# Mixing weights and gate parts made on ScalarE, a later first owner and an earlier dot for its partner, in a product-key retrieval layer on eight cores

**Profile.** The page is one execution under the profiler, slowest core; times in us unless marked ns, Lnnn a source line. Parts: engine busy times, 40 slices in busy tenths (PEclk is TensorE's granted clock), DMA queues, the critical chain, the costliest instruction groups (busy, mean ns, idle before and its releaser), DMA issues.

```text
span 432.6 us, 5719 instructions; the slowest of 8 cores (422.2 to 432.6 us)
## 1 busy us (share of the span) xinstructions
PE 328.1 (76%) x2299; PEld 163.8 (38%) x2299; DVE 228.8 (53%) x521; ACT 68.3 (16%) x180; POOL 57.5 (13%) x44
## 2 busy tenths in 40 slices
PE   2999999999978899954856767577577586567545
PEld 1344444444334654221323556443243232233213
DVE  4433000000541401030293599889999999899674
ACT  2532000000412300000030324011111111111111
POOL 1000000000000000000023000104152251334500
PEclk9999999999969757986776588957886977966568
DMA  8999999999999999999999999794999999999960
GB/s 230 329 340 343 335 346 336 348 317 334 342 342 341 345 346 333 311 342 344 344 342 350 342 342 342 240 314 167 297 330 351 348 336 340 345 340 345 344 239 32
DMA packets 16251, 137.73 MB, mean 318 GB/s; under 512 B 2243, under 2 KB 2627, under 8 KB 4427
## 3 DMA queue, kind: packets, MB, share of 16 engines
q1 hardware_dynamic: 10832, 75.77, 52.0%
q0 software_dynamic: 5056, 61.21, 41.5%
q10 hardware_dynamic: 336, 0.37, 0.4%
HBM read 142.99 MB, written 0.26 MB: 331 GB/s over the span
## 4 chain that ended last, share of the span: by engine, by line
PE 44%; DMA 29%; issue 14%; DVE 12%; ACT 2%; DVEq 0%; ACTq 0%; POOLq 0%
DMA ring<-in_w_pq 15%; DMA ring<-in_peer_uv,rows 12%; PE psum L496 7%; PE psum L488 7%; PE psum L455 4%; PE psum L478 3%; PE psum L655 3%; DVE ring L1338 2%; PE psum L539 2%; PE psum L513 2%; PE psum L767 2%; DVE ring L1352 2%; DMA square<-in_rows 1%; PE psum L829 1%; PE psum L669 1%
## 5 line engine op out<-in xcount | busy, mean ns | idle before, releaser
L415 POOL DMA_INDIRECT ring<-in_peer_uv,rows x30 | 45.5, 1515 | 338.0 <-DVE rows L1299 217.5
L1338 DVE SCALAR_TENSOR_TENSOR ring<-ring,keep,rows_sb 128x2048 f32<-128x2048 f32 x24 | 56.3, 2349 | 8.6 <-DMA ring<-in_peer_uv,rows 8.6
L829 PE MATMUL psum<-ring,hT 128*32 128x384 f32 x248 | 34.3, 633 | 28.4 <-DVE hT L1435 19.3
L1352 DVE SCALAR_TENSOR_TENSOR ring<-ring,psum 128x2048 f32<-128x2048 f32 x24 | 54.9, 2289 | 1.1 <-PE psum L805 1.1
L722 PE MATMUL psum<-ring,qpT 128*32 128x256 f32 x256 | 24.9, 532 | 19.7 <-DMA ring<-in_w_pq 19.2
L1168 DVE COPY qp<-psum 128x512 f32<-128x512 f32 x1 | 0.7, 692 | 70.6 <-PE psum L513 70.6
L496 PE MATMUL psum<-ring,hT 128*128 128x512 f32 x64 | 34.9, 626 | 0.0
L488 PE MATMUL psum<-ring,hT 128*64 128x512 f32 x128 | 30.6, 623 | 0.0
L805 PE MATMUL psum<-rows_sb,ckv 32*128 32x512 f32 x96 | 19.2, 879 | 9.7 <-DVE ring L1352 9.3
L989 ACT ACTIVATE acted<-dot 128x2 f32<-128x2 f32 (+1 forms) x32 | 6.6, 205 | 102.1 <-DVE ring L1352 85.5
L722 PEld LDWEIGHTS psum<-ring,qpT 128*32 128x32 f32 x256 | 8.8, 141 | 34.5 <-DMA ring<-in_w_pq 26.9
(11 more groups left out here) (303 smaller groups left out, 484.5 us busy)
## 6 DMA issues: line engine op xcount, KB each, us to landing
ring<-in_w_ch SPq DMA_DIRECT2D x16, 1024.0 KB, 21.4
ring<-in_w_wo SPq DMA_DIRECT2D x16, 1024.0 KB, 26.1
ring<-in_w_pq SPq DMA_DIRECT2D x16, 1024.0 KB, 31.7
ring<-in_w_b SPq DMA_DIRECT2D x8, 1024.0 KB, 19.3
ring<-in_w_kvq SPq DMA_DIRECT2D x8, 960.0 KB, 19.7
ring<-in_w_uq SPq DMA_DIRECT2D x3, 768.0 KB, 15.5
ring<-in_x_all SPq DMA_DIRECT2D x2, 1024.0 KB, 9.7
ring<-in_w_uk SPq DMA_DIRECT2D x2, 1024.0 KB, 13.1
```

The costliest lines, as they stand in the source:

```text
L415: pool.indirect_dma_start(o, None, source, bass.IndirectOffsetOnAxis(ap=index, axis=0), bounds_check=pieces * N_KEYS * N_KEYS - 1, oob_is_ ...
L829: mm(out_most[rows_of(j), :], mixing[:, g, :], v_part(g, j, 0, 3), start=False, stop=False)
L1338: ins = nc.vector.scalar_tensor_tensor(out=spare_slot if owner else slot("u", g), in0=slot("u", g), scalar=1.0 if g < KEPT else keep[:, g: ...
L1352: nc.vector.scalar_tensor_tensor(out=slot("u", g), in0=slot("u", g), scalar=1.0, in1=partner_h1, op0=ALU.mult, op1=ALU.mult, accum_out=dot ...
```

**Old kernel.**

- median of 3 runs: 433.37 us (430.71 to 436.39)
- the profiled execution, its own time: 434.4 us
- its span on the slowest core (core 5): 432.6 us
- spans of the 8 cores: 422.2 to 432.6 us
- mean granted TensorE clock, core 5: 0.820
- PE, DVE, ACT, POOL busy: 76%, 53%, 16%, 13% of the span
- moved by the transfer engines: 137.73 MB, mean 318 GB/s

**Reference program.**

```python
def block(xb):
    q = (xb @ w_query).reshape(PEER_BLOCK, PEER_HEADS, 2, D_HALF)
    s = jnp.einsum('thcd,ckd->thck', q, sub_keys).astype(jnp.float32)
    top_s, top_i = lax.top_k(s, PEER_TOPK)
    cand = top_s[:, :, 0, :, None] + top_s[:, :, 1, None, :]
    cand = cand.reshape(PEER_BLOCK, PEER_HEADS, PEER_TOPK * PEER_TOPK)
    best_s, best_c = lax.top_k(cand, PEER_TOPK)
    ...
    idx = i1 * N_KEYS + i2
    g = jax.nn.softmax(best_s, axis=-1)
    u = expert_u[idx]
    a = jax.nn.gelu(jnp.einsum('thkd,td->thk', u, xb).astype(jnp.float32), approximate=False)
    w = (g * a).astype(xb.dtype)
    return jnp.einsum('thk,thkd->td', w, expert_v[idx])
```

**Change tried.**

1. `KEPT` goes from 8 to 9 and `FIRST_OWNER` from 3 to 4: tile 8 is always fetched whole, tile 3 is no owner, 28 entries are looked up instead of 29, and 23 tiles own instead of 24.
2. The mixing matrices are no longer prepared by VectorE (`weigh_picks`). VectorE only inverts the gate sum; ScalarE scales the gates (`scale_gate`), and in `mix` makes one weight a partition and scales `same_token` by it.
3. The gate parts are made by ScalarE in four instructions ahead of `mix(1)`, and TensorE turns the gate table ahead of the lookups. The lookups use five banks, run in one piece, and `mix_rows(2)` follows them.
4. Token rows are made and turned for the first owner (with the first four made) before the others. `weigh(3)` stands before the first owner, whose partner dot is formed into the spare slot before its own dot. `mix_rows(3)` stands behind the first spread.

```diff
-KEPT, FIRST_OWNER, LAST_OWNER = 8, 3, 26
+KEPT, FIRST_OWNER, LAST_OWNER = 9, 4, 26
...
-TOKEN_GROUPS = -(-N_OWNERS // 4)
+TURNS = ((0, 1), (1, 4)) + tuple((i, min(i + 4, N_OWNERS)) for i in range(4, N_OWNERS, 4))
...
-LOOKUP_BANKS = 6
+LOOKUP_BANKS = (2, 4, 5, 6, 7)
...
             mix_rows(1)
+            pe.wait_ge(sc_copied, 2)
+            pe.wait_ge(token_gates_parted, J)
+            mm(ps[3][:, :P], same_token, gate_parts.rearrange("p g j -> p (g j)"), start=True, stop=True
+               ).then_inc(token_gates_turned, 1)
             pe.wait_ge(table_copied, 1)
-            pe.wait_ge(sc_copied, 2)
             pe.wait_ge(key1T_copied, N_GROUPS)
-            for i in range(10):
+            for i in range(N_ENTRIES):
                 look_up(i)
             mix_rows(2)
-            for i in range(10, N_ENTRIES):
-                look_up(i)
-
+
+            pe.wait_ge(lookup_read, N_ENTRIES)
             turn_token_rows(0)
-            pe.wait_ge(lookup_read, N_ENTRIES)
-            pe.wait_ge(token_gates_parted, 1)
-            mm(ps[3][:, :P], same_token, gate_parts.rearrange("p g j -> p (g j)"), start=True, stop=True
-               ).then_inc(token_gates_turned, 1)
+            spread_partner_h1(0)
+            mix_rows(3)
             pe.wait_ge(token_gates_copied, 1)
-            spread_partner_h1(0)
+            turn_gates(0)
+            turn_token_rows(1)
             for g in range(OWNERS[0], LATE[0]):
                 mix_rows(g)
...
+            def scale_gate(batch):
+                tiles = slice(batch * TOPK, (batch + 1) * TOPK)
+                act.wait_ge(gate_inverted, batch + 1)
+                nc.scalar.activation(gate[:, tiles], gate[:, tiles], ACT.Copy, scale=gsum[:, 2:3]).then_inc(gated, 1)
+                act.wait_ge(gated, batch + 1)
+
...
-                if g % TOPK == 0:
-                    act.wait_ge(gated, g // TOPK + 1)
-                nc.scalar.activation(mixing[:, g, :], mixing[:, g, :], ACT.Copy, scale=acted[:, g, 0:1]
+                nc.scalar.activation(weight[:, g:g + 1], acted[:, g, 0:1], ACT.Copy, scale=gate[:, g:g + 1]
+                                     ).then_inc(weighted, 1)
+                act.wait_ge(weighted, g + 1)
+                nc.scalar.activation(mixing[:, g, :], same_token[:, 0:T], ACT.Copy, scale=weight[:, g:g + 1]
                                      ).then_inc(mixing_ready, 1)
...
+            scale_gate(1)
+            for j in range(J):
+                nc.scalar.activation(gate_parts[:, :, j], gate[:, :], ACT.Copy,
+                                     scale=EARLY.cut(early, "block_mask")[:, j:j + 1]).then_inc(token_gates_parted, 1)
             mix(1)
-            mix(2)
...
-            weigh_picks(1)
-            shape = [P, TILES, J]
-            dve.wait_ge(gated, BATCHES)
-            tt(gate_parts, gate[:, :].unsqueeze(2).to_broadcast(shape),
-               EARLY.cut(early, "block_mask").unsqueeze(1).to_broadcast(shape), ALU.mult).then_inc(token_gates_parted, 1)
-
-
+
+            make_token_rows(0, 4)
+            weigh(3)
+
+
+            g = OWNERS[0]
+            wait_gathered(dve, g)
+            weigh_for_partner(g, spare_slot, partner_read)
+            make_token_rows(4, N_OWNERS)
             step(ts(keep[:, skippable], skipped[:, skippable], -1.0, 1.0, ALU.mult, ALU.add))
+            dve.wait_ge(partner_read, 1)
+            nc.vector.scalar_tensor_tensor(out=slot("u", g), in0=slot("u", g), scalar=1.0, in1=h1_rows, op0=ALU.mult,
+                                           op1=ALU.mult, accum_out=dot[:, g, 0:1]).then_inc(used["u"], 1)
+            pick_gate(g)
```

More of the change, by code:

```diff
@@ L786, in v_part, with turn_token_rows @@
                 return slot("v", g).rearrange("p (q j n) -> p j q n", q=4, j=J)[:, j, lo:lo + n]
[L788 to L793, removed]
+            def turn_token_rows(turn):
+                pe.wait_ge(token_rows_ready, 1 if turn < 2 else 2)
+                if turn:
+                    pe.wait_ge(token_rowsT_copied, turn)
+                for i in range(*TURNS[turn]):
                     for j in range(J):
@@ L799, in spread_partner_h1 @@
             def spread_partner_h1(i):
-                pe.wait_ge(token_rowsT_copied, i // 4 + 1)
-                if i:
+                if i == 1:
+                    pe.wait_ge(partner_read, 1)
+                elif i:
                     pe.wait_ge(used["u"], OWNERS[i - 1] + 1)
+                pe.wait_ge(token_rowsT_copied, 1 + next(n for n, turn in enumerate(TURNS) if i < turn[1]))
                 for j in range(J):
@@ L984, in _ @@
             softmax_gate(0)
+            scale_gate(0)
             def mix(g):
@@ L1016, in _, with copy_token_rows @@
             nc.scalar.copy(table, ps[2][:, 0:N_KEYS]).then_inc(table_copied, 1)
+            scale_gate(1)
+            for j in range(J):
+                nc.scalar.activation(gate_parts[:, :, j], gate[:, :], ACT.Copy,
+                                     scale=EARLY.cut(early, "block_mask")[:, j:j + 1]).then_inc(token_gates_parted, 1)
             mix(1)
-            mix(2)
[L1021 to L1026, removed]
             act.wait_ge(token_gates_turned, 1)
             nc.scalar.copy(token_gates, ps[3][:, 0:P]).then_inc(token_gates_copied, 1)
+            mix(2)
+            def copy_token_rows(turn):
+                lo, hi = TURNS[turn]
+                act.wait_ge(token_rows_turned, turn + 1)
+                at = slice(lo % 4 * P, (lo % 4 + hi - lo) * P)
+                nc.scalar.copy(wide_places[lo // 4][:, at], ps[2][:, at]).then_inc(token_rowsT_copied, 1)
+            copy_token_rows(0)
+            mix(3)
+            copy_token_rows(1)
             for g in range(OWNERS[0], TILES):
@@ L1031, in _ @@
                 i = g - OWNERS[0]
-                if i % 4 == 1 and i // 4 + 1 < TOKEN_GROUPS:
-                    copy_token_rows(i // 4 + 1)
+                if i % 4 == 1 and i // 4 + 2 < len(TURNS):
+                    copy_token_rows(i // 4 + 2)
             deviation(5, 3)
@@ L1299, in pick, with invert_gate_sum @@
                     nc.vector.tensor_copy(rows[:, 0:KEPT], row_f[:, 0:KEPT]).then_inc(rows_ready, 1)
-            def weigh_picks(batch):
-                tiles = slice(batch * TOPK, (batch + 1) * TOPK)
+            def invert_gate_sum(batch):
                 dve.wait_ge(gate_exped, batch + 1)
[L1304 to L1309, removed]
+                if batch:
+                    dve.wait_ge(gated, batch)
+                nc.vector.reciprocal(gsum[:, 2:3], gsum[:, 1:2]).then_inc(gate_inverted, 1)
             def make_keys(n):
@@ L1320, in _ @@
             pick(0)
-            weigh_picks(0)
+            invert_gate_sum(0)
             dve.wait_ge(count_ready, 1)
@@ L1360, in weigh_for_partner, with join_rows @@
                     op0=ALU.is_equal, op1=ALU.mult, accum_out=partner_gate[:, g:g + 1]).then_inc(partner_gated, 1)
+            def join_rows(g):
+                i = OWNERS.index(g)
+                dve.wait_ge(mixing_ready, g + 1)
+                dve.wait_ge(partner_weighted, i + 1)
+                nc.vector.scalar_tensor_tensor(out=mixing[:, g, :], in0=token_rows[:, i, :],
+                                               scalar=partner_weight[:, g:g + 1], in1=mixing[:, g, :], op0=ALU.mult,
+                                               op1=ALU.add).then_inc(mixing_joined, 1)
             dve.wait_ge(h1_copied, J)
@@ L1366, in _ @@
                 make_keys(n)
+            invert_gate_sum(1)
             weigh(1)
@@ L1428, in _ @@
             ts(late_rows[:, 5:6], row_f[:, LATE[1]:TILES], 8.0, 7.0, ALU.mult, ALU.add).then_inc(rows_ready, 1)
-            dve.wait_ge(token_rows_ready, 1)
-            for g in range(OWNERS[0], TILES):
+            dve.wait_ge(token_rows_ready, 2)
+            join_rows(g)
+            for g in range(OWNERS[1], TILES):
                 weigh(g)
[L1432 to L1435, removed]
-                        scalar=partner_weight[:, g - 1:g], in1=mixing[:, g - 1, :], op0=ALU.mult, op1=ALU.add
-                        ).then_inc(mixing_joined, 1)
+                if g - 1 in OWNERS[1:]:
+                    join_rows(g - 1)
                 if g in OWNERS:
-                    weigh_for_partner(g)
+                    weigh_for_partner(g, slot("u", g), used["u"])
+                    pick_gate(g)
             dve.wait_ge(most_done, 1)
```

37 lines of the change are left out of this document (21 added, 16 removed).

**Predicted.** Gathered bytes were taken to bound the program's tail, with 8.9 us of transfer hole in front. 434.4 - (8.9 - 3.6) + 1.2 + 0.2 = 430.5, less 1.0 for the median: 429.5 us, range 425.5 to 434.5.

**After the run.** New time over old: 0.9894, so faster.

The changed kernel takes 429.12 us (median of 20 runs) against 433.5 for the kernel before in the same job; the ratio is 0.9894 with a 95% interval of 0.9865 to 0.9922, a gain of 3.4 to 5.9 us. The ratio and its interval leave out the executions in which a die ran at a lower clock (2 of 20 before, 6 of 20 after, these at 440.1 to 444.4 us). The forecast was 429.5.

What follows compares the result with a forecast made beforehand.

Steps and rivals of the forecast that it cites:

- The hole: Core 5's transfers, 276 to 300 us: idle time falls from 8.9 us to 3.6 (0 to 4.8).
- Tile 8: Its gather waits only for tile 1's matmuls, is issued near 268.5 instead of 277.76, and follows tile 7 without a gap.
- Tile 9: Its gather is issued at 278.4 after the second row list; the delay is hidden with 2.1 us to spare.
- Work put before the lookups: ScalarE and TensorE ahead of the lookups: first lookup from 266.2 to 268.2, second row list +0.6 us (0.3 to 1.0).
- The rival of that step: Lookups wait for ScalarE: each microsecond beyond 2.0 delays tiles 10 on one for one; gain gone at 3.9 more; chance 0.07.
- Tile 10: Gather issued at 286.2 instead of 293.99, over at 290.3 after VectorE's second cut and own dot; gap 3.1 us.
- Tile 12: Gather needs join 5 at 298.0, is issued at 299.4 to 300.2; gap 0 or 1.7 us, taken as 0.5.
- Bytes: Gather queue: 26 rows more are fetched, 0.43 MB, +1.2 us at 342 GB/s.
- Tail: Chain behind the last landing: the extra ScalarE instruction of mix stands on it once, +0.2 us.
- The loop: VectorE's waits for gathers shrink from 8.6 us to about 7.5; ScalarE's later mixing_ready stays covered; transfers stay the bound.

Runs made afterwards that it cites:

- experiment 2: The kernel before with KEPT at 9 alone (tile 8 sure, FIRST_OWNER still 3): 439.25 us, ratio 0.9995.
- experiment 4: The kernel before with KEPT 9 and FIRST_OWNER 4, tile 3's matmuls behind the first spread, nothing moved to ScalarE: 433.55 us, ratio 0.9865.
- experiment 5: The changed kernel run again unaltered, on another chip than the first result: 435.39 us, ratio 0.9909 to the kernel before.
- experiment 6: The kernel before with KEPT 9 and FIRST_OWNER 4, nothing moved to ScalarE, run a second time beside the changed kernel: 434.39 us, ratio 0.9872.
- experiment 3: The changed kernel with every row of all 32 tiles fetched, none skipped: 446.05 us, ratio 1.0138 to the kernel before.
- experiment 7: The changed kernel with 3 instead of 6 warming matmuls: 433.82 us, ratio 0.9868 to the kernel before.
- experiment 11: The changed kernel with the first owner's own dot ahead of its partner dot: 436.09 us, ratio 0.9877 to the kernel before.
- experiment 9: The changed kernel with the second batch's gate scaling, gate parts and gate table turn behind the lookups again: 432.67 us, ratio 0.9809 to the kernel before.
- experiment 10: The changed kernel with the gate table behind the lookups again and 3 instead of 6 warming matmuls: 430.87 us, ratio 0.9786 to the kernel before.
- experiment 12: The changed kernel with gate table behind the lookups, 3 warming matmuls and the first owner's own dot first: 432.51 us, ratio 0.9831 to the kernel before.
- experiment 8: The changed kernel with twelve further scalings on ScalarE ahead of the gate parts: 438.96 us, ratio 0.9977 to the kernel before.

**Why the prediction was right, and where not.**

- **The hole.** Forecast: 8.9 us on core 5, 3.6 left. The hole was the right place (experiments 2 and 4 move the time as they move it), but of what was left the size was off: 0.4 on the slowest core of the profile, 1.2 as a mean over cores. That 0.4 is luck of this execution: in experiment 5 the same kernel leaves 6.4 on its slowest core and 2.2 as a mean. Of the 8.9 before, part was that core's own: the mean was 5.8. So the net removal, forecast 5.3, was 4.6 as a mean over the cores.
- **Tile 8.** Issue forecast near 268.5, seen at 265.55, and no idle engine from 276 to 282. Right; but experiment 2 shows that it gains nothing by itself.
- **Tile 9.** Forecast: issued at +26.3, released by the row list. It left at +28.8 behind the matmuls of tile 2, which now stand behind the lookups; the prediction had reckoned with the list alone.
- **Work put before the lookups.** This term was sized too small. Forecast: 2.0 us for the first lookup, +0.6 for the row list. On the profiled core it was 3.9 and 2.3. ScalarE's five instructions were sized rightly (1.36 us, and 0.3 for the sixth). Left out was what a longer idle of TensorE does: tile 1's matmuls at the half clock, 0.9 us more. The gate table took 0.6, not 0.4. The keys and their copy were also nearly 1 us later by the same clock before any of it (ScalarE's copy of the table at +11.8 against +10.9), which no part of the change explains. Medians over the eight cores show how much one profile says: the list comes at 24.8 to 26.6 with the old order (the kernel before, experiments 2, 4 and 6) and at 27.0 to 27.8 with the new one (the changed kernel, experiments 3, 5, 7 and 11), 1.6 us later as a mean of the runs; the first lookup is 2.5 later. Taking the gate work back (experiments 9, 10, 12) gives 24.7 to 26.0 for the list.
- **The rival of that step.** Its mechanism is real, one for one (experiment 8), and it was met in part: the change likely gave back here some of what its owners won (experiment 9).
- **Tile 10.** Forecast: issued at +34.1, over at +38.2, as it would wait out the cut of token rows and the own dot. It started at +36.1, late with the row list, and was over at +37.5. The gap of 3.1 us taken for it did not appear.
- **Tile 12.** Forecast near +48, seen +52.0. Taken gap 0.5. The join of tile 5, forecast at +45.9, came at +47.5, late with the list. The prediction then gave 1.4 to 2.2 us from it to the issue; it took 4.6, since the next turn of token rows stands before the matmuls of tile 5, and both ran at the half clock:

```profile
294.80 1.94 PE L797 MATMUL psum<-early,qpT 128*32 128x128 f32 x32
296.51 1.51 PE L837 MATMUL psum<-ring,hT 128*32 128x384 f32 x8
```

In experiment 5 this is where much of the idle time is (0.59 of transfer share in 308 to 316 us on the slowest core).
- **Bytes.** Forecast 0.43 MB more, found 0.22 on core 5 and 0.22 to 0.33 on all, 17 rows and not 26. That is 0.8 us at 342 GB/s, and at the price of experiment 3 (some 10 us for 5.43 MB) the term of 1.2 us is rather 0.5.
- **Tail.** Forecast +0.2, found +0.8: 0.3 from ScalarE, the rest from the warming matmuls at a lower clock. How much of that rest belongs to the change is not shown: they take 3.5 to 4.5 us over the cores before, 3.7 to 5.0 after and 3.4 to 4.9 in experiment 5, where the whole distance is 11.09.
- **The loop.** The join waits for ScalarE once, for the first owner (0.58 us); in the loop no join does. VectorE's waits for gathers are 7.3 us, forecast 7.5. Right.

With the terms as measured the gain is 4.6 - 0.5 - 0.8 = 3.3 us as a mean over the cores, where 3.9 was forecast and 4.6 (3.4 to 5.9) measured. The metric is the slowest core, and there is more to win there: the longest idle time of a core falls from 9.2 to 2.7 us. So the forecast total was close in part by luck, by errors that met: too much hole left standing and too many bytes on one side, a late row list, a longer tail and one core's 8.9 us in place of the mean 5.8 on the other.

**What to carry to other kernels.**

A hole in a transfer queue is closed only when every issue behind it is early enough: move the first one alone and the hole moves on. In a stage that hangs on one serial stretch, put nothing ahead of it on any engine in its order, however idle that engine looks; count also the clock that the next matmuls lose by the longer wait. Read holes on several cores against an event of that core, as one core's front stage shifts everything behind it.

**What the runs showed of the hardware that was not expected.**

An indirect gather's issue on GpSimd waits for the two-operand SBUF instruction of VectorE that is running when it comes, and not for the one that follows. At 293.99 before the change it outlasted an own dot by 0.9 us. In the changed kernel the issue of 283.28 met the cut of token rows (283.08 to 283.87) and was over at 284.74, 0.9 us behind its end, while the own dot was already running. The forecast had it wait for both. Other cores bear it out: in the profiles of the changed kernel and of experiment 5, all 16 issues of tile 10 began beside that cut and were over 0.85 to 0.89 us behind its end, each with the own dot running by then. The Trainium skill, GPSIMD Engine Reference, section Key points, has GpSimd contend with VectorE when that has two SBUF inputs; the trace agrees for the first instruction (1.46 us against 0.99) and not for the dot that followed.

The warming matmuls cost more than they give: six took 4.97 us on the slowest core of the changed kernel, to speed up matmuls that take 0.78 instead of 1.31 us; with three the medians are 1.6 us lower (experiment 7) and 1.8 (experiment 10).
